# Expert 0 of a mixture-of-experts layer: its rows gathered from DRAM instead of picked by products

**Profile.** One profiled execution on the slowest core, in us unless ns is written; L12 is line 12 of the kernel. 1 busy time (PEld: TensorE's weight loads), 2 busy tenths in 40 slices (PEclk: granted clock), 3 DMA queues, 4 the chain that ended last, 5 costly groups with the idle time before them and its releaser, 6 DMA issues.

```text
span 1032.0 us, 26525 instructions
## 1 busy us (share of the span) xinstructions
PE 860.4 (83%) x11818; PEld 646.7 (63%) x11818; DVE 372.1 (36%) x578; ACT 194.3 (19%) x389; POOL 339.6 (33%) x361
## 2 busy tenths in 40 slices
PE   4699977757959999999999319996899999999930
PEld 2599944447955777777776205695667777777720
DVE  1578969642271211211210082135322112122006
ACT  1544156341111100100100031122001001001001
POOL 3248724210024244343343422001423433433242
PEclk9899989976958999999999659998699999999975
DMA  9983549992187999999999895015599999999823
GB/s 361 309 275 111 216 166 380 398 387 90 39 331 272 394 413 417 415 417 414 413 412 390 293 356 204 1 41 237 207 382 406 412 416 415 415 414 413 339 81 142
DMA packets 82261, 314.65 MB, mean 305 GB/s; under 512 B 16144, under 2 KB 34980, under 8 KB 57488
## 3 DMA queue, kind: packets, MB, share of 16 engines
q1 hardware_dynamic: 59840, 272.12, 67.0%
q0 software_dynamic: 17184, 39.39, 10.5%
q10 hardware_dynamic: 5168, 2.16, 0.8%
HBM read 304.56 MB, written 21.13 MB: 316 GB/s over the span
## 4 chain that ended last, share of the span: by engine, by line
PE 76%; DMA 7%; DVE 6%; ACT 4%; issue 3%; POOL 2%; ACTq 1%; POOLq 0%; SPq 0%; DVEq 0%
PE ps L668 75%; DMA raw<-in_w_in_even 1%; DMA ysl<-yrow,stab 1%; DMA raw<-in_w_mod 1%; DMA gb<-ysl,di 1%; DMA par<-modd 1%; DVE y L1763 1%; DMA modd<-mset 1%; POOL small L477 1%; ACTq L1139 1%; DMA mgain<-in_norm_g 1%; PE ps L726 1%; DVE gb L1760 1%; DVE gb L1762 0%; DVE tmp L1533 0%
## 5 line engine op out<-in xcount | busy, mean ns | idle before, releaser
L668 PE MATMUL ps<-wring,xT 128*32 128x256 f32 x6144 | 343.0, 383 | 4.4 <-issue 2.5
L668 PEld LDWEIGHTS ps<-wring,xT 128*32 128x32 f32 x6144 | 239.6, 111 | 101.4 <-issue 8.8
L620 POOL DMA_INDIRECT ysl<-yrow,stab x96 | 95.7, 996 | 289.4 <-ACT yrow L1315 252.9
L668 PE MATMUL ps<-wring,hT 128*32 128x256 f32 x3072 | 172.5, 379 | 1.9 <-issue 1.9
L668 PEld LDWEIGHTS ps<-wring,hT 128*32 128x32 f32 x3072 | 120.7, 110 | 47.4 <-issue 2.8
L1722 DVE TENSOR_TENSOR hid<-ps,sg 128x384 f32<-128x384 f32 x32 | 17.9, 558 | 324.0 <-ACT sg L1309 324.0
L612 POOL DMA_INDIRECT xg<-xs,stab x90 | 91.8, 1020 | 36.5 <-issue 26.8
L668 PE MATMUL ps<-H,hTh 128*128 128x256 f32 x336 | 99.5, 296 | 0.0
L668 PE MATMUL ps<-H,hTl 128*128 128x256 f32 x336 | 97.5, 290 | 0.0
L668 PE MATMUL ps<-L,hTh 128*128 128x256 f32 x336 | 97.2, 289 | 0.0
L668 PE MATMUL ps<-raw,cS 128*32 128x256 f32 x768 | 56.4, 438 | 28.7 <-DMA raw<-in_w_mod 25.2
(11 more groups left out here) (239 smaller groups left out, 845.6 us busy)
## 6 DMA issues: line engine op xcount, KB each, us to landing
wring<-in_w_gate_exp SPq DMA_DIRECT2D x64, 1024.0 KB, 12.8
wring<-in_w_up_exp SPq DMA_DIRECT2D x64, 1024.0 KB
wring<-in_w_down_exp SPq DMA_DIRECT2D x64, 1024.0 KB, 18.3
raw<-in_w_mod SPq DMA_DIRECT2D x48, 1024.0 KB, 10.3
raw<-in_w_in_even SPq DMA_DIRECT2D x10, 1024.0 KB, 20.0
par<-modd POOLq DMA_DIRECT2D x10, 1024.0 KB, 12.0
raw<-in_w_out_even SPq DMA_DIRECT2D x4, 1024.0 KB, 13.0
raw<-in_w_fnet SPq DMA_DIRECT2D x4, 1024.0 KB, 23.3
```

What stands on the lines that cost most here:

```text
L620: pool.indirect_dma_start(out=ysl4, out_offset=bass.IndirectOffsetOnAxis(ap=stab[:, 16 * s + e:16 * s + e + 1], axis=0), in_=yrow3[:, s, : ...
L668: return nc.tensor.matmul(out, a, b, start=start, stop=stop)
```

**Old kernel.**

| what | before |
|---|---|
| median of three runs (lowest, highest) | 1036.8 us (1031.81, 1037.89) |
| the profiled execution's own time; its span | 1033.77 us; 1032.0 us |
| TensorE busy | 860.4 us, 83% of the span |
| share of the chain that ended last: TensorE; DMA | 76%; 7% |
| the 48 products of `x_picked`, first layer: start, length | 300.62 us, 11.80 us |
| the same, second layer | 724.10 us, 11.80 us |
| two ScalarE copies into `xT`, first layer | 0.87 us |
| slot table written on VectorE, first layer: start, length | 300.10 us, 0.46 us |
| into-hidden matmuls of expert 0; of expert 1, first layer | 13.01 us; 10.57 us |
| granted TensorE clock, 300 to 313 us; 345 to 560 us | 0.50; 1.00 |

**Task.**

```python
def hier_moe(h, w_rg, b_rg, w_re, b_re, w_gate, w_up, w_down):
    x = h.reshape(-1, D)                                   # 384 x 1024
    g_prob = jax.nn.softmax(x @ w_rg + b_rg)               # one group of 4
    g_p, g_idx = lax.top_k(g_prob, 1)
    ...
    e_p, e_idx = lax.top_k(jax.nn.softmax(e_sel), 2)       # two experts of that group
    weights = g_p * e_p / jnp.sum(e_p, axis=-1, keepdims=True)
    ...
    hid = silu(einsum('nd,edf->nef', x, w_gate)) * einsum('nd,edf->nef', x, w_up)
    hid = hid * combine[:, :, None]
    return einsum('nef,efd->nd', hid, w_down).reshape(B, L, D)
```

**Patch.** Expert 0 is treated as the other experts are: its rows are gathered from `xs` and transposed on VectorE. The slot table, the products with it, the two ScalarE copies and the load of the slot numbers go.

```diff
# GpSimd, before the scatter of h
-                pool.dma_start(iota[:], consts[:, C_N:C_ALL]).then_inc(s_iota, 16)
...
# GpSimd, once the scatter has landed
                 pool.wait_ge(s_xsc, 96 * (l + 1))
-                pool.wait_ge(s_xtp, l + 1)
+                gather(0)
                 gather(1)
+                pool.wait_ge(s_xT, NE * l + 1)
                 gather(2)
...
# TensorE
-                def x_picked():
-
-                    pe.wait_ge(s_oh, l + 1)
-                    pe.wait_ge(s_h, 6 * l + 6)
-                    v = [h[:, t, :].rearrange("p (c k) -> p k c", k=8) for t in range(TB)]
-                    for k in range(8):
-                        for t in range(TB):
-                            last = mm(ps[:, k // 4, 128 * (k % 4):128 * (k % 4) + CAP], v[t][:, k, :], oh[:, t, :], t == 0, t == 2)
-                    last.then_inc(s_xtp, 1)
...
-                x_picked()
                 expert(0)
...
# ScalarE
-                act.wait_ge(s_xtp, l + 1)
-                for b in range(2):
-                    last = nc.scalar.activation(
-                        xT[:, 0, :, 128 * b:128 * b + 128].rearrange("p s (k n) -> p k s n", k=4),
-                        ps[:, b, :].rearrange("p (k n) -> p k n", k=4)[:, :, 0:CAP].rearrange("p k (s n) -> p k s n", s=GROUPS), ACT.Copy)
-                last.then_inc(s_xT, 1)
...
# VectorE, in the routing
-            link(V.scalar_tensor_tensor(out=rank, in0=pos[:, :, 0:1], scalar=1.0, in1=sel[:, :, 0:1], op0=ALU.add, op1=ALU.mult))
-            dve.wait_ge(s_iota, 16 * (l + 1))
-            V.tensor_tensor(oh[:], iota[:, 0:CAP].unsqueeze(1).to_broadcast([128, 3, CAP]), rank.to_broadcast([128, 3, CAP]),
-                            ALU.is_equal).then_inc(s_oh, 1)
...
# VectorE, the transpose of gathered rows
-                    dve.wait_ge(s_xT, count(NE * l + e, i, 1))
-                    dve.wait_ge(s_xg[e % 2], count(48 * ((NE // 2 - 1 + e % 2) * l + (e + 1) // 2), i, 24))
+                    if e or l:
+                        dve.wait_ge(s_xT, count(NE * l + e, i, 1))
+                    dve.wait_ge(s_xg[e % 2], count(48 * (NE // 2 * l + e // 2 + 1), i, 24))
...
+                x_transposed(0)
                 expert(0)
```

More of the change, by code:

```diff
@@ L215, in build @@
         pairs = [(ga, gb), (xg, yrow), (place("ga2", 1024, over=o_th), place("gb2", 1024, over=o_th + 4096))]
-        oh = place("oh", 288, f32, [3, CAP], over=o_s + 12288)
-        iota = place("iota", 128, over=o_s + 16384)
         xTo = place("xTo", 1024, f32, [8, 128], over=o_s + 12288)
@@ L300, in build @@
         s_rg, s_re, s_sel, s_cum, s_route = sem("gate_in"), sem("gate_exp"), sem("selected"), sem("counted"), sem("routed")
-        s_xsc, s_xtp, s_xT = sem("x_scattered"), sem("x_picked"), sem("x_T")
+        s_xsc, s_xT = sem("x_scattered"), sem("x_T")
         s_xg = [sem(f"x_gathered{i}") for i in range(2)]
@@ L304, in build @@
         s_yev, s_ysc = sem("y_evac"), sem("y_scattered")
-        s_iota, s_oh = sem("slots_in"), sem("slots_of_tokens")
         s_ga, s_gu = [sem(f"pair_gathered{t}") for t in range(TB)], sem("pair_used")
@@ L1406, in route @@
             dve.wait_ge(s_cum, l + 1)
-            cnt, c01, tot, rank = v(512, 16), rt[:, 416:432], rt[:, 432:448], rt[:, 568:571].unsqueeze(2)
+            cnt, c01, tot = v(512, 16), rt[:, 416:432], rt[:, 432:448]
             link(V.tensor_copy(cnt, ps[:, 7, 48:96].rearrange("p (t w) -> p t w", t=3)))
```

**Outcome.** Slower: a run takes 1.5% more time than it did.

The changed kernel takes 1051.46 us, the median of four runs (1050.36 to 1052.07); the kernel before took 1036.07 us beside it. The ratio is 1.0151, with a 95% interval of 1.0128 to 1.0173: slower by 15.4 us. All ratios here are those on record; they differ from the quotient of the two medians by up to about 0.0015. The profiled execution took 1050.36 us, with a span of 1048.5 us.

What follows compares the result with a forecast made beforehand. The end was taken as set by how soon TensorE starts each layer's first expert. Delays of 8.7 and 10.1 us, 18.9 us together, on 1036.8 us gave 1055.7 us, taken as 1055.0 us; range 1050 to 1060 us.

Steps and rivals of the forecast that it cites:

- the added gathers: GpSimd, expert 0's rows: the sum counts the time from gather issue to transpose, and no separate cost for the gathers as work.
- Handed on whole: Loop of experts: one unbroken stretch of matmuls, 233.34 us in the first layer, should pass a later start whole to the end.
- weight loads could not win it back: Rival, loop of experts: weight loads pace it with slack to win the delay back, about 1037 us; within 1% had chance 0.05.
- The removed products: TensorE before expert 0: 11.8 us of products and two ScalarE copies ran beside the scatter.
- The clock: TensorE, expert 0: about the same warm-up after longer idling, first 5 us at half clock; could move the time a few microseconds.
- The sum of 18.9 us: Start of expert 0, both layers together: 8.7 us later in the first and 10.1 us in the second.
- The term that was mis-sized: Second layer: expert 0 would start at 747.0 us in place of 736.86 us, 10.1 us later.
- The slot table: VectorE before the scatter: no longer building the slot table lets the scatter start about 0.6 us earlier.
- The other terms: Before expert 0: first gather's issue to its transpose 4.93 and 5.00 us, the transpose 1.64 and 1.62 us.

**Why the prediction was right.**

**Main cause.** Expert 0 used to work on rows that products on TensorE picked straight from `h` while the scatter to DRAM was still on its way. With the change it waits for the scatter to land, for a gather and for a transpose: TensorE idles 23.3 us in the first layer and 23.8 us in the second, and expert 0 starts 8.6 and 9.1 us later after the routing products (24.41 against 15.77 us, 24.92 against 15.78 us). The kernel before with that wait alone, all its work unchanged, took 1055.46 us, a ratio of 1.0174 (1.0134 to 1.0215); the change gives 1.0151 (1.0128 to 1.0173). So the wait makes the whole loss of 15.4 us.

**The wait, not the work.** The prediction took the added gathers as free in themselves. Within the noise they are: put behind the gathers of experts 1 and 2, with nobody waiting, they left the time at 1034.82 us against 1035.84 us. It had not seen that their place matters. With the same gathers ahead of expert 1's, and expert 0 not held, the kernel took 1046.02 us, because expert 1's rows then landed behind weight loads, 5.2 us after their last issue in place of 1.2 us. In the changed kernel expert 1's rows are also later, by 3.3 us in the first layer and 2.2 in the second (start of their transpose, counted from the routing products), but TensorE starts expert 0 late too, frees ring units late, and the weight loads come after that gather: in the first layer the transpose of expert 1 begins at 324.49 us, and the first freed unit is refilled from 329.16 us on.

**Handed on whole.** The prediction said that the loop of experts, an unbroken stretch of matmuls, would pass the delay on to the end and that weight loads could not win it back. It was passed on nearly whole. The stretch in the first layer is 233.34 us in both traces. Expert 1 begins 7.7 and 9.5 us later after the routing products, 17.2 us together, and the two profiled spans differ by 16.5 us; the other 0.7 us lies in parts of the kernel that the change does not touch.

**The removed products.** The prediction said that the 11.8 us of products ran beside the scatter and that taking them away gains nothing. With the products kept and expert 0 held for the extra gather and a transpose, the kernel took 1053.70 us, a ratio of 1.0171 that lies within the interval of the change.

**The clock.** The prediction expected about the same warm-up for expert 0 after a longer idle time. Expert 0 took 12.09 and 13.23 us where it took 13.01 and 12.90 us before, and 13.15 and 13.21 us with the products kept ahead of the wait. The products had run at a granted clock of 0.50 throughout and did not raise it.

**The sizes.** The sum of 18.9 us was too large, and the 1055.0 us taken from it lies 3.5 us above the measured time; measured are 15.4 us between the medians. Expert 0 began 17.8 us later in the two layers together. The term that was mis-sized is the second layer's: 10.1 us were forecast, 9.1 us were measured. The forecast carried over the old time of the scatter's landing there, 5.58 us from the end of the last issue (735.40 us) to the first gather (740.98 us); after the change it was 4.30 us (742.47 to 746.77 us). The last issue of the kernel before is

```profile
734.43 0.97 POOL L607 DMA_INDIRECT xs<-h,di  x1 [0.30 <-issue]
```

In the second layer this stretch took 5.2 to 5.6 us in the three measured kernels in which expert 0 runs while the scatter lands, and 4.3 to 4.4 us in the three in which it waits for rows gathered from the scattered buffer; in the first layer it took 4.1 to 4.2 us in all six. Why was not tried. The slot table was forecast at 0.6 us per layer: without it the scatter's first issue came 0.57 us sooner after the routing products in the first layer, and 0.27 us in the second. The other terms held: from the first gather to its transpose 4.93 and 5.00 us, as forecast, and a transpose of 1.55 us for 1.6. Beyond the sum, expert 0 passed 0.9 us faster in the first layer, with 3 us at a granted clock of 0.50 where it was 5 us before, and 0.3 us slower in the second. The last 1.1 us, between the spans and the medians, are within the spread of the kernel before (1031.81 to 1037.89 us).

**The parts of the delay.** With expert 0's rows gathered from an input, so that the gather need not wait for the scatter, expert 0 started 3.8 and 4.0 us sooner than in the changed kernel and the time was 1042.49 us. The landing of the scatter is thus close to half of the later start of expert 0. The Trainium skill, on the page "DMA: Bandwidth & Descriptors", section "Anatomy of one DMA — SWDGE (gpsimd) path", puts most of a transfer's fixed 2.0 us on the receipt of the write, heaviest when DRAM is written. The traces agree with the direction: in the changed kernel the next step came 4.1 and 4.3 us after the last issue of the scatter into DRAM, and 1.2 us after the last issue of the gather into SBUF (319.36 to 320.58 us). They do not measure the receipt by itself, because the scatter was still moving data: its last issue ended at 742.47 us in the second layer, and the DMA engines were busy until about 745 us (the last three columns are granted clock, DMA share and GB/s).

```profile
743.00:745.00 2.00, 0.00 (x0) 0.00 (x0) 0.00 (x0) 0.00 (x0) 0.00 (x0) 0.50 0.98 389
745.00:747.00 2.00, 0.00 (x0) 0.00 (x0) 0.00 (x0) 0.00 (x0) 0.23 (x1) 0.50 0.06 23
```

**What to carry to other kernels.**

Products that look like waste beside a gather that exists anyway may be what hides the round trip through DRAM: before removing them, compare when their result is ready with when the scatter, the gather and the transpose would be. The first item of a loop has nothing ahead of it to hide behind, so a path that is free for items 1 to 15 can be on the critical path for item 0. And of several gathers in one queue, the one that is needed first goes first, ahead of the bulk loads that its consumer will trigger.

**What the runs showed of the hardware.**

That a gather's landing depends so much on what else is in flight was not expected. The three gathers of expert 1 in the first layer had their rows ready 1.2 us after the last issue in the kernel before, with the DMA engines nearly idle (a share of 0.02 from 319.8 to 321.1 us). With three other gathers put ahead of them, they came behind weight loads of 1 MB each, and the rows were ready 5.2 us after the last issue, at a DMA share of 1.03. The kernel before shows the same for expert 2, whose gathers are issued while weight loads run: 5.5 us (323.76 to 329.28 us), at a share of 1.03.

```profile
322.75 1.01 POOL L612 DMA_INDIRECT xg<-xs,stab  x1 [0.30 <-issue]
...
329.28 1.61 DVE L1715 STREAM_TRANSPOSE xT<-xg 128x768 f32<-128x768 f32 x1 [0.79 <-DMA xg<-xs,stab]
```

The Trainium skill, page "DMA: Bandwidth & Descriptors", section "Queues, rings and completion order", says that each DMA engine takes turns between its queues a packet at a time; the late gather agrees with that, but no run here shows the turns themselves.

With those three gathers put ahead and the rows of expert 1 late, TensorE was idle for 4.76 us. The granted clock was 0.98 in the 3 us in which the idling began and 0.50 (1.2 GHz) in the 6 us after them, and expert 1 took 12.63 us in place of 10.57 us.
